# Halving the key products on GpSimd before VectorE sums them, in a two-layer hybrid decoder step

**Trace summary.** How to read it: one execution, slowest core, us unless ns; L and a number is a source line. 1 busy time by engine, 2 the same in 40 slices (tenths; PEclk the granted TensorE clock), 3 DMA queues, 4 the chain that set the end, 5 groups by cost and what they waited for, 6 DMA issues and landing times.

```text
span 3023.3 us, 41743 instructions
## 1 busy us (share of the span) xinstructions
PE 2740.4 (91%) x16732; PEld 2577.2 (85%) x16732; DVE 1305.9 (43%) x1560; ACT 728.9 (24%) x1100; POOL 889.6 (29%) x553
## 2 busy tenths in 40 slices
PE   4968858999899999999998798979989999999996
PEld 3968755666798999999998698968879999999995
DVE  5188895222236333333334610277363333333336
ACT  3311004334223111111121422235132121111111
POOL 3266651000024333332232221140233233332330
PEclk9989876979799999999999899968999999999998
DMA  3387766767311111111111111240311111111111
GB/s 116 115 298 250 263 211 202 235 203 245 132 56 35 42 49 49 42 49 42 42 56 48 74 49 49 67 162 1 109 28 50 42 50 47 49 49 42 49 44 56
DMA packets 121643, 286.61 MB, mean 95 GB/s; under 512 B 20118, under 2 KB 21015, under 8 KB 121019
## 3 DMA queue, kind: packets, MB, share of 16 engines
q1 hardware_dynamic: 84474, 170.34, 16.6%
q10 hardware_dynamic: 36736, 113.72, 12.1%
q0 software_dynamic: 320, 1.05, 0.1%
HBM read 262.86 MB, written 22.18 MB: 94 GB/s over the span
## 4 chain that ended last, share of the span: by engine, by line
PE 75%; DVE 12%; DMA 5%; issue 4%; ACT 2%; POOL 1%; SPq 1%; ACTq 0%; POOLq 0%; DVEq 0%
PE G L615 61%; DMA XT<-in_ck 3%; PE M L807 3%; PE M L748 3%; DVE KTMP L1548 2%; PE G L771 2%; DVE QT L1514 2%; DVE XT L1533 1%; DVE KT L1491 1%; PE G L796 1%; PE G L660 1%; DMA XT<-in_xs 1%; DVE KT L1477 1%; PE G L774 1%; POOL WLO L1912 0%
## 5 line engine op out<-in xcount | busy, mean ns | idle before, releaser
L1912 POOL TENSOR_TENSOR WLO<-WRAW,WHI 128x1024 fp32r<-128x1024 f32 x192 | 464.9, 2427 | 1383.8 <-ACT WHI L1319 831.8
L615 PE MATMUL G<-HHI,WHI 128*128 128x344 f32 x3408 | 736.1, 325 | 48.6 <-DVE XT L1601 17.6
L615 PE MATMUL G<-HLO,WHI 128*128 128x344 f32 x3408 | 733.5, 324 | 0.0
L615 PE MATMUL G<-HHI,WLO 128*128 128x344 f32 x3408 | 727.0, 322 | 0.0
L615 PEld LDWEIGHTS G<-HHI,WHI 128*128 128x128 f32 x3408 | 580.8, 191 | 53.1 <-issue 41.0
L615 PEld LDWEIGHTS G<-HLO,WHI 128*128 128x128 f32 x3408 | 586.2, 192 | 0.0
L615 PEld LDWEIGHTS G<-HHI,WLO 128*128 128x128 f32 x3408 | 576.1, 190 | 0.0
L1730 DVE TENSOR_TENSOR XT<-XT,G 128x1032 f32<-128x1032 f32 x192 | 235.9, 1229 | 404.3 <-PE G L615 388.0
L615 PE MATMUL G<-HIDH,WHI 128*128 128x344 f32 x1056 | 224.0, 321 | 14.0 <-issue 14.0
L1319 ACT ACTIVATE WHI<-WRAW 128x1024 fp32r<-128x1024 f32 x108 | 112.3, 1056 | 492.5 <-PE G L615 492.5
L615 PE MATMUL G<-HIDH,WLO 128*128 128x344 f32 x1056 | 225.4, 322 | 0.0
(11 more groups left out here) (285 smaller groups left out, 2894.7 us busy)
## 6 DMA issues: line engine op xcount, KB each, us to landing
WRAW<-in_w ACTq DMA_DIRECT2D x192, 512.0 KB, 3.6
XT<-in_ck SPq DMA_DIRECT2D x256, 256.0 KB, 4.0
XT<-in_cv SPq DMA_DIRECT2D x128, 256.0 KB, 3.5
HF<-in_cv SPq DMA_DIRECT2D x128, 256.0 KB, 3.6
XT<-in_xp SPq DMA_DIRECT2D x2, 4096.0 KB, 16.7
x_scr<-XT SPq DMA_DIRECT2D x1, 4128.0 KB, 11.7
XT<-x_scr SPq DMA_DIRECT2D x1, 4128.0 KB, 13.7
out_y<-XT SPq DMA_DIRECT2D x8, 516.0 KB, 3.1
```

The source lines that it names most:

```text
L615: mm = pe.matmul(out[:, c], w, x[:, c * TC:(c + 1) * TC], start=first and n == 0, stop=last and n == 2)
L1912: TT(WLO[:, s], WRAW[:, s], WHI[:, s].bitcast(F32), ALU.subtract).then_inc(w_lo, 1)
```

**Old kernel.**

- median of 3 runs: 3026.98 us (3024.86 to 3037.59)
- profiled execution, its own time: 3025.05 us, span 3023.3 us
- PE / DVE / ACT / POOL busy: 91% / 43% / 24% / 29%
- 200 to 300 us: PE, DVE, POOL busy: 77.89, 86.24, 62.06 us
- 300 to 400 us: PE, DVE, POOL busy: 76.47, 86.39, 56.02 us
- 200 to 300 us: granted TensorE clock, DMA busy share: 0.87, 0.76
- chain of waits, 140 to 480 us: key pages landing 26.8%, DVE key sums (L1548) 19.3%, issue 15.4%, DVE multiply (L1533) 11.8%, POOL product (L1952) 2.1%

**Task.**

```python
def fox_sample(q, k, v, logf, k_past, v_past, logf_past):
    ...
    s_past = (jnp.einsum('bqhd,bkhd->bhqk', q, k_past.astype(q.dtype)).astype(jnp.float32) * scale
              + (f_q[..., :, None] - f_cum[..., None, :p_len]))
    ...
    p = jax.nn.softmax(jnp.concatenate([s_past, s_new], axis=-1), axis=-1).astype(v.dtype)
...
hs = rms_norm(xs, norm_mix[layer])
a, q, k, v, lf, cnew = even_project(hs, w_in_even[e], b_forget_even[e], conv_a[e], state_conv_a[e])
att = fox_sample(q, k, v, lf,
                 gather_pages(cache_k[e], page_table),
                 gather_pages(cache_v[e], page_table),
                 gather_pages(cache_logf[e], page_table))
xs = xs + jnp.concatenate([a, att], axis=-1) @ w_out_even[e]
```

**Patch.** GpSimd, after its multiply of two pages, adds numbers 32 to 63 of each head onto numbers 0 to 31, with a wait of its own between the two operations. The signal that its pages are ready comes with the add. VectorE sums 32 numbers a head for those pages, and still 64 for its own.

```diff
                 if g:
-                    key_sums(g - 1, KPS[(g - 1) % 3], KD, k_mul, kp_red)
+                    key_sums(g - 1, KPS[(g - 1) % 3], KD, k_mul, kp_red, HD // 2)
...
                 if g < GROUPS:
                     wait(dve, k_added, b - 1)
-                    key_sums(g, KDS[slot], 0, kd_mul, kd_red)
-
-            def key_sums(g, pages, p0, multiplied, summed):
+                    key_sums(g, KDS[slot], 0, kd_mul, kd_red, HD)
+
+            def key_sums(g, pages, p0, multiplied, summed, width):
                 dve.wait_ge(multiplied, g + 1)
                 at = (g % 8) * PG + p0
                 nc.vector.tensor_reduce(KTMP[:, (g // 8) % 2, at:at + 2].rearrange("p g h -> p (g h)"),
-                                        pages.rearrange("p g (h d) -> p (g h) d", d=HD),
+                                        pages.rearrange("p g (h d) -> p (g h) d", d=HD)[:, :, 0:width],
                                         AX.X, ALU.add).then_inc(summed, 1)
...
                     ring = KPS[slot]
-                    TT(ring, ring, QB[:, b % 2:b % 2 + 1, :].to_broadcast([P, PG - KD, NW * P]), ALU.mult).then_inc(k_mul, 1)
+                    own.link(TT(ring, ring, QB[:, b % 2:b % 2 + 1, :].to_broadcast([P, PG - KD, NW * P]), ALU.mult))
+                    heads = ring.rearrange("p g (h d) -> p (g h) d", d=HD)
+                    TT(heads[:, :, 0:HD // 2], heads[:, :, 0:HD // 2], heads[:, :, HD // 2:HD], ALU.add).then_inc(k_mul, 1)
```

**Outcome.** The kernel now needs 0.57% more time.

The kernel became slower: 3043.34 us (median of 20 runs, 3026.43 to 3058.56) against 3024.43 us of the kernel before (20 runs, 3013.83 to 3044.78), ratio 1.0057 with a 95% interval of 1.0037 to 1.0077, some 17 us. Single runs of one kernel spread by about 30 us, so the traces are read by what moved inside the stage, and the times by their ratios. A convolution stretch is the time from the start of a convolution's first VectorE instruction (L1567) to the end of its last (L1598).

What follows compares the result with a forecast made beforehand. The stage from 140 to 480 us was taken as bound by key pages landing, VectorE's key sums and its multiply, with GpSimd now setting the pace in undisturbed stretches. Sum: 3027 + 10 - 5 = 3032 us, 8 times in 10 between 3012 and 3052.

Steps and rivals of the forecast that it cites:

- The outcome held likeliest: Whole kernel: time within 0.5% of before, chance 0.58; slower by over 0.5% had 0.27, faster by over 0.5% 0.15.
- VectorE's saving would turn into waiting: Sample group's key stage: VectorE's shorter sums save 36 us, but it waits for GpSimd's products about as much longer.
- GpSimd would set the pace ahead of the first convolution: First nine units of three groups: GpSimd's own work of 13.4 us exceeds 11.3 and 12.4 us; some 10 us lost.
- in the convolution units shorter sums and GpSimd's longer step would about cancel: Twelve convolution units, VectorE having over 10 us of other work every third unit: perhaps 5 us won.
- GpSimd could not use the convolutions to catch up: Convolution units: VectorE's ring holds only three groups, so GpSimd can't use all of VectorE's other-work time.
- The other side: Key stage: GpSimd's lag hides in the ring, 0.3 us a group saved, 19 us: 3008 us; faster by over 0.5%: 0.15.
- room for 77 us of adds: Before GpSimd's 64 key products: 131 us idle, so 64 adds of 1.2 us fit on the average, though idle lies unevenly.

**Why the prediction was right on the whole, and where its sum was wrong.**

The forecast was 3032 us, between 3012 and 3052, slightly slower than before. The measured 3043 us (ratio 1.0057) lies in the range, but well over half of the loss came from a term that the sum did not have: the sum forecast 5 us of loss where 17 were measured, and the range was wide enough to cover it. The outcome held likeliest, a change within 0.5% (0.58), did not come; slower by over 0.5% had 0.27.

**The main cause.** VectorE's convolution instructions are held behind GpSimd's. The four convolution stretches, each from a convolution's first VectorE instruction to the end of its last, are unchanged code and grew from 36.9 to 48.4 us (+11.5 us) on the path to the row maximum over the scores, which itself moved by 18.3 us. With the add replaced by short GpSimd copies only in the 16 groups around the convolutions, 48 adds kept, the stretches fell to 31.9 us and the kernel took 1.0008 (0.9982 to 1.0033) of the time before, against 1.0057 (1.0037 to 1.0077) with all adds. Of the 16.5 us by which these stretches fell, 5.0 us are holds that the kernel before had already.

**That VectorE's saving would turn into waiting.** Right in the trace. Its sums fell by 34 us, and its wait for GpSimd's products grew from 4 to 44 us. With the add and full sums of 64 numbers the kernel took 1.0050 (1.0023 to 1.0077) of the time before: no difference from the change is measured, to within about 10 us, where 34 us on the path would have given about 1.017.

**That GpSimd would set the pace ahead of the first convolution, 13.4 us for three groups and a weight difference.** Right where GpSimd has no gap: 13.4 and 13.5 us in a stretch of the trace after. What it costs was put at 10 us over the first nine units (nine times 1.5 us is 13.5; the rest was dropped without a reason); the first convolution started 5.9 us later. The term was too large. The 11.3 and 12.4 us that it was read from are the two shortest units there in the kernel before; the three before them, also of three groups, took 14.6, 15.9 and 13.5 us, with late pages in them, and had more room for the add.

**That in the convolution units shorter sums and GpSimd's longer step would about cancel, with 5 us won.** This is the step that failed. From the first convolution's start to the row maximum the changed kernel lost 12.4 us (18.3 - 5.9) more. Outside the stretches the two did about cancel (12.4 - 11.5 = 0.9 us lost, not 5 won), but the 11.5 us inside them had no term. The sum took VectorE's other work there as fixed, and asked only whether GpSimd had the time. In the kernel before, GpSimd had gaps inside a convolution (it stood 1.7, 1.3 and 2.5 us waiting for pages before its last product in the first three) and ran out of pages towards its end, which let some of VectorE's instructions through at their own length. The changed kernel's GpSimd has more to do beside a convolution, and in the second one it worked through without a gap, so nearly every VectorE instruction there waits for one of GpSimd's to end: an instruction on eight numbers took 1.23 us on average before and 2.22 us after. The trace before had the warning: a group of four instructions, one of which took 0.23 us, with a mean above 1.2 us and 0.1 us idle before them in all. That GpSimd could not use the convolutions to catch up, since its ring holds three groups, was right: around the end of each one or after it, it stood 7.5 to 10.2 us waiting for pages.

**The length of the step by itself.** The remaining 5 to 7 us of the loss are what the longer step costs outside the stretches, less what the shorter sums save. Counted from the kernel with the shorter sums and no second step (0.9967), the add costs some 27 us: 11.2 us in the stretches (37.2 to 48.4 us) and, as an estimate from these ratios and traces, some 16 us outside them. Outside the stretches the row maximum moved by 3.5, 6.8 and 12.0 us against the kernel before with a second GpSimd step of 1.19, 1.29 and 1.44 us. These are single profiled executions, and the row maxima of the changed kernel and of the one with full sums lay 9.1 us apart though their ratios don't differ measurably, so how the cost grows with the length stays open.

**The other side, 19 us faster if page loads and VectorE set the pace.** The condition did not hold, and the price was too high as well, even with GpSimd's work left as it was. With the shorter sums and no add at all the kernel took 0.9967 (0.9946 to 0.9988) of the time before, 10 us less; VectorE's wait for its own pages grew from 38 to 62 us, which takes 24 of the 34 us that its sums were shorter.

**What to carry to other kernels.**

Before giving GpSimd more work on data in SBUF, look at what VectorE does meanwhile, and find in the trace VectorE instructions whose duration is far above what the same shape takes elsewhere, with no idle time before them: here those were held instructions, and a further GpSimd instruction beside them was paid by both engines (2.22 us in place of 0.23 us, and an add of 2.15 us in place of 1.26 us). Idle time of an engine is not free capacity where its idleness is what lets its neighbour run: GpSimd's 131 us before its products looked like room for 77 us of adds. And where a consumer with slack is made quicker at the cost of a producer, the saving can become a wait. Two runs that each take out one side, here the sums without the add and the add without the shorter sums, show what each is worth.

**What the runs showed of the hardware.**

- In the convolutions VectorE and GpSimd take turns by whole instructions, and a tiny one waits as well: a copy of two numbers a partition took 1.14 us beside an add, 0.17 us beside short copies. GpSimd pays as well: its add of 1.26 us took 2.15 us there.
- Not all VectorE instructions are held. The 64 multiplies with one operand in PSUM took 1.20 to 1.22 us in both kernels, and the 128 full sums of 1024 numbers 1.20 to 1.22 us in the kernel before, though GpSimd was at work beside many of them.
- Several short GpSimd instructions on 8 numbers let VectorE through where one add of about their total length, on 512, doesn't: with five linked copies (1.19 us) for the add (1.29 us) the four convolution stretches took 31.8 us instead of 48.4 us.
